# The last 192 rows of an expert's down product as tiles of 128 and 64 rows

## The chip, the cores and the metric

The kernel runs on one core of one Trainium2 chip. What counts is the device time of one execution, in microseconds (us). Shown are the median of three plain executions and, from one further execution, a profile with its own time.

## The reference

One layer of a diffusion backbone: a mixer (long convolution and attention) over 1024 tokens of 1024 channels, then a mixture of 16 experts in which each expert chooses its 128 tokens. The change lies in the expert stage. What is computed there, all in 32-bit floats:

```python
D_MODEL, SEQ, N_EXPERTS, D_EXPERT = 1024, 1024, 16, 2752      # cap = 2 * 1024 // 16 = 128 tokens per expert
xg = jax.vmap(lambda hb, ib: hb[ib])(h, idx)                  # 128 chosen tokens per expert
a = jnp.einsum("becd,edf->becf", xg, w_gate)
u = jnp.einsum("becd,edf->becf", xg, w_up)
y = jnp.einsum("becf,efd->becd", jax.nn.silu(a) * u, w_down)
y = y * gates[..., None]                                      # added into the output rows of the chosen tokens
```

An expert's three weight matrices hold 3 x 2752 x 1024 floats, 33.8 MB; all of them are read once.

## The kernel before, in words

**Blocks.** The 2752 hidden columns of an expert are taken in six blocks: five of 512 columns and a last one of 192 (`narrow`, b = 5). The program handles two experts in one pass, 12 blocks (`BLOCKS`, numbered n); pass 0 is written out, passes 1 to 7 are one loop (`over_experts`). For a block, TensorE computes the gate and the up product, ScalarE the SiLU of the gate (`sil`), VectorE its product with up (`hid`). TensorE transposes `hid` in tiles so that hidden columns lie on partitions (line 1167), and the down product adds tile after tile into two PSUM banks of 512 output columns (`down`), with the 128 tokens as the stationary operand's columns.

**Units.** Weights come in units of at most 2048 floats per partition (1 MB), 33 per expert: for a wide block two of gate, two of up, two of down, each of 12 matmuls; for the narrow block two of "both" (gate and up side by side, 384 columns) and one of down. A ring of 11 slots (`wring`) takes them; SyncE issues the load of a unit when the slot's previous unit has been used by TensorE (semaphore w_ps, lines 712 and 722).

**Two terms.** To keep the precision of 32-bit floats, each operand is split into a high part in TensorE's fast 32-bit format (fp32r) and a low part, the difference. ScalarE writes the high part of a unit into a ring of six slots (`hring`, line 1480), VectorE then the low part over the raw weights (`lring`, line 1941); the same is done for the transposed hidden tile (`hidT_hi` line 1492, `hidT_lo` line 1955). A product is three matmuls (`split3`, lines 303 to 305): high x high, high x low, low x high.

**The narrow block before.** Its 192 columns are two tiles of 96 rows. The down unit is one load of 96 partitions x 2 x 1024 floats; its product is two tiles x two halves x three matmuls, 12 matmuls of 96 rows and 512 columns.

**Order.** It is written out by hand and alike on all engines: while block n's gate and up units are multiplied, block n-1 is transposed, and its down units follow. Each engine works its instructions in order; ScalarE and VectorE run some units ahead of TensorE.

Two more places are spoken of below: line 871, an early stage that multiplies operands of 64 rows, among the matmuls of 128 rows of line 855; and the loads of `wo` (line 673), 64 partitions each, once into the lower and once into the upper half.

Of the kernel before, what the change touches and what calls it, by code (L numbers as in the profile page):

```python
# [7 lines left out]
P = 128  # L8
DM = 1024
# [20 lines left out]
FF = 2752  # L30
# [79 lines left out]
def build(nc, t, out):  # L110
# [14 lines left out]
    fp32, fp32r = mybir.dt.float32, mybir.dt.float32r  # L125
# [340 lines left out]
    FB = 512  # L466
# [50 lines left out]
    tile_rows = lambda b: width(b) // 2 if b == NB - 1 else P  # L517
    tiles = lambda b: width(b) // tile_rows(b)
# [10 lines left out]
    loads = lambda u: 2 if UNIT[u][0] == "both" else 1  # L529
    UNITS = len(UNIT)  # L530
    SKIPPED = UNIT.index(("down", -1, 0))
    w_base[SKIPPED % RW] -= 16
# [18 lines left out]
    def rows_of(kind, n):  # L551
        return tile_rows(BLOCKS[n][1]) if kind == "down" else P

    def landed(eng, i, u):

        slot = [16 * loads(m) for m in range(u % RW, UNITS, RW)]
        eng.wait_ge(w_in[u % RW], i * sum(slot) + (w_base[u % RW] + sum(slot[:u // RW + 1])))
# [4 lines left out]
    def _(sp):  # L562
# [153 lines left out]
        def load_down(i, n, h, u):  # L716

            ee, b = (-1, NB - 1) if n < 0 else BLOCKS[n]
            r, tn = tile_rows(b), tiles(b) // parts_of("down", n)
            need(sp, "w_ps", i * UNITS + (u - RW + 1))  # L720
            c0 = b * FB + h * tn * r
            sp.dma_start(wring[u % RW][0:r, 0:tn * DM].rearrange("p (j c) -> p j c", c=DM),
                         t["w_down"][0, bass.ds(i * 2 + ee, 1), c0:c0 + tn * r, :].squeeze(0).rearrange(
                             "(j p) c -> p j c", p=r)).then_inc(w_in[u % RW], 16)
# [114 lines left out]
    def _(pe):  # L839
# [318 lines left out]
        def hidden_transposes(i, n, b):  # L1158

            pe.wait_ge(S["hid_ok"], i * PAIR + (n + 1))  # L1160
            need(pe, "hlo_ok", i * PAIR + (n - 1))
            if b in (2, 3):
                e = i * 2 + (1 if n >= NB else 0)
                pe.wait_ge(S["xf_ok"], e * 2 + (b + 1))
            r = tile_rows(b)
            for j in range(tiles(b)):
                last = pe.transpose(bank[4 + n % 2][0:r, j * P:(j + 1) * P], hid[:, n % 2, j * r:(j + 1) * r], ident[:, :])  # L1167
            last.then_inc(S["hidT_ps"], 1)

        def down(i, n, b, h, u):  # L1170
            if h == 0:
                pe.wait_ge(S["hlo_ok"], i * PAIR + (n + 1))
                if b == 0:
                    need(pe, "ye_ok", i * 2 + (1 if n >= NB else 0))
            pe.wait_ge(S["lo_ok"], i * UNITS + (u + 1))
            r, tn = tile_rows(b), tiles(b) // parts_of("down", n)
            for jj in range(tn):
                j = h * tn + jj
                for half in (0, 1):
# [34 lines left out]
    def _(act):  # L1214
# [273 lines left out]
        def hidden_out(i, n, b):  # L1488
            act.wait_ge(S["hidT_ps"], i * PAIR + (n + 1))
            need(act, "w_ps", i * UNITS + (last_of("down", n - 2) + 1))  # L1490
            r, tn = tile_rows(b), tiles(b)
            act.activation(hidT_hi[0:r, n % 2, 0:tn, :], bank[4 + n % 2][0:r, 0:tn * P].rearrange("p (a b) -> p a b", b=P),  # L1492
                           ACT.Copy).then_inc(S["hidT_ok"], 1)
# [57 lines left out]
    def _(v):  # L1551
# [386 lines left out]
        def low_unit(i, kind, n, u):  # L1938
            c, r = columns(kind, n), rows_of(kind, n)
            v.wait_ge(S["hi_ok"], i * UNITS + (u + 1))  # L1940
            v.tensor_tensor(lring[u % RW][0:r, 0:c], wring[u % RW][0:r, 0:c], hring[u % RH][0:r, 0:c].bitcast(fp32),  # L1941
                            ALU.subtract).then_inc(S["lo_ok"], counts(i, u))

        def hidden(i, n, b):
# [5 lines left out]
            v.tensor_tensor(hid[:, n % 2, 0:w], sil[:, 0:w], up, ALU.mult).then_inc(S["hid_ok"], 1)  # L1950

        def low_hidden(i, n, b):
            r, tn = tile_rows(b), tiles(b)
# [66 lines left out]
```

## Time and profile before

| | |
|---|---|
| median of three runs | 2464.52 us (2457.05 to 2475.47) |
| the profiled execution's own time | 2467.76 us |
| its span, first to last instruction | 2466.0 us |
| mean granted clock of TensorE | 0.971 |
| busy: TensorE 93%, VectorE 73%, ScalarE 60%, GpSimd 16% | of the span |
| memory read 616 MB, written 21 MB | 258 GB/s over the span |

Busy time is the time in which an engine executes an instruction. Matmuls overlap, so what one costs in a row of them is the distance from start to start, not its duration. "PEld" is the loading of a matmul's stationary operand. A wait is the idle time of an engine just before an instruction, put down to whatever released it. The expert stage takes the last 1470 us or so of the span.

### The profile page before, as it was taken

To read this page: it belongs to the slowest core of one execution; us is meant where nothing else is said; L and a number is where in the kernel's file an instruction comes from. 1 tells how busy PE (TensorE), PEld (TensorE's weight loads), DVE (VectorE), ACT (ScalarE), POOL (GpSimd) and SP (SyncE) were. 2 spreads that over 40 slices of the span, in tenths; PEclk is the share of its full clock that TensorE was granted. 3 is DMA by queue.
4 is the path that set the end of the run, shared out by engine and by line. 5 is a ranking of instruction groups with operands and counts; after the bars stand their busy time and mean duration, and the time that the engine had idled before them with its cause. 6 is when DMAs were issued, how large, how long until landed. Compare 5 with 4: busy or idle time off the path is not lost.

```text
span 2466.0 us, 31089 instructions
## 1 busy us (share of the span) xinstructions
PE 2301.6 (93%) x10778; PEld 1801.5 (73%) x10778; DVE 1798.2 (73%) x1592; ACT 1468.1 (60%) x1549; POOL 391.2 (16%) x241
## 2 busy tenths in 40 slices
PE   7988999979998954999999999999999999999997
PEld 4367885556665853888888887888888887888886
DVE  5268345465554346898898897898898887898886
ACT  2154120256664343777777776777777776777775
POOL 0037002146561000010010010110110110110110
PEclk9999999989999976999999999999999999999999
DMA  7853204010001354999999999999999999999996
GB/s 254 309 194 106 69 26 168 9 37 1 0 1 52 120 187 175 359 384 377 362 385 369 370 382 359 382 370 370 384 372 374 379 368 369 382 366 365 375 363 218
DMA packets 313075, 646.70 MB, mean 262 GB/s; under 512 B 14968, under 2 KB 76924, under 8 KB 312354
## 3 DMA queue, kind: packets, MB, share of 16 engines
q1 hardware_dynamic: 305930, 622.85, 70.6%
q0 software_dynamic: 6176, 22.02, 3.2%
q8 instruction: 57, 0.93, 0.2%
q10 hardware_dynamic: 888, 0.70, 0.1%
q14 instruction: 24, 0.20, 0.0%
HBM read 616.16 MB, written 20.97 MB: 258 GB/s over the span
## 4 chain that ended last, share of the span: by engine, by line
issue 68%; PE 15%; POOL 8%; POOLq 4%; DMA 2%; DVE 1%; ACT 1%; ACTq 0%; DVEq 0%; SPq 0%
POOL prob L799 5%; PE psum L221 4%; PE psum L303 3%; PE psum L305 3%; PE psum L304 3%; POOLq L828 1%; POOL xg L813 1%; POOLq L830 1%; POOL out L831 1%; DMA wmod<-in_w_mod 1%; POOLq L775 1%; POOL rtmp L773 1%; PE psum L232 1%; POOLq L766 0%; PE psum L1036 0%
## 5 line engine op out<-in xcount | busy, mean ns | idle before, releaser
L1941 DVE TENSOR_TENSOR lring<-wring,hring 128x2048 fp32r<-128x2048 f32 (+1 forms) x528 | 1165.6, 2253 | 165.2 <-ACT hring L1480 164.7
L1480 ACT ACTIVATE hring<-wring 128x2048 fp32r<-128x2048 f32 (+1 forms) x528 | 960.8, 1893 | 73.7 <-DMA wring<-in_w_down 48.6
L303 PE MATMUL psum<-hring,xe_hi 128*128 128x512 f32 (+1 forms) x1408 | 553.2, 393 | 13.5 <-DVE lring L1941 8.8
L305 PE MATMUL psum<-hring,xe_lo 128*128 128x512 f32 (+1 forms) x1408 | 544.2, 387 | 0.0
L304 PE MATMUL psum<-lring,xe_hi 128*128 128x512 f32 (+1 forms) x1408 | 543.3, 386 | 0.0
L303 PEld LDWEIGHTS psum<-hring,xe_hi 128*128 128x128 f32 x1408 | 265.7, 189 | 63.5 <-DVE lring L1941 10.1
L305 PEld LDWEIGHTS psum<-hring,xe_lo 128*128 128x128 f32 x1408 | 265.5, 189 | 51.8
L304 PEld LDWEIGHTS psum<-lring,xe_hi 128*128 128x128 f32 x1408 | 266.3, 189 | 48.9
L303 PE MATMUL psum<-hring,hidT_hi 128*128 128x512 f32 (+1 forms) x704 | 275.1, 391 | 1.4 <-DVE hidT_lo L1955 1.4
L304 PE MATMUL psum<-lring,hidT_hi 128*128 128x512 f32 (+1 forms) x704 | 274.5, 390 | 0.0
L305 PE MATMUL psum<-hring,hidT_lo 128*128 128x512 f32 (+1 forms) x704 | 274.3, 390 | 0.0
L827 POOL TENSOR_TENSOR idx_out<-idx,zero_i 128x1 uint32<-128x1 uint32 x16 | 32.6, 2038 | 1343.2 <-DVE yb L1964 1343.2
L1492 ACT ACTIVATE hidT_hi<-psum 128x512 fp32r<-128x512 f32 x96 | 54.0, 562 | 282.4 <-PE psum L1167 282.3
L799 POOL TENSOR_TENSOR prob<-prob,prcp 128x1280 f32<-128x1280 f32 x64 | 148.9, 2339 | 159.8 <-DVE prcp L1834 158.9
L303 PEld LDWEIGHTS psum<-hring,hidT_hi 128*128 128x128 f32 (+1 forms) x704 | 132.2, 188 | 31.9 <-issue 2.0
L305 PEld LDWEIGHTS psum<-hring,hidT_lo 128*128 128x128 f32 (+1 forms) x704 | 132.1, 188 | 27.8
L304 PEld LDWEIGHTS psum<-lring,hidT_hi 128*128 128x128 f32 (+1 forms) x704 | 132.2, 188 | 26.6
L1410 ACT ACTIVATE probT<-psum 128x512 f32<-128x512 f32 x128 | 70.8, 596 | 79.4 <-PE psum L1052 79.3
L1830 DVE TENSOR_REDUCE nmax<-psum 128x1 f32<-128x1280 f32 x64 | 95.3, 1491 | 20.8 <-PE psum L1030 20.6
L1052 PE MATMUL psum<-ident,prob 128*128 128x128 f32 x640 | 95.5, 277 | 16.0 <-DVE probT L1825 7.7
L1052 PEld LDWEIGHTS psum<-ident,prob 128*128 128x128 f32 x640 | 72.6, 141 | 38.0 <-ACT probT L1410 15.0
L1029 PE MATMUL psum<-kT_hi,qT 128*128 128x512 f32 (+1 forms) x192 | 82.8, 432 | 5.7 <-ACT prob L1399 5.0
(288 smaller groups left out, 2857.2 us busy)
## 6 DMA issues: line engine op xcount, KB each, us to landing
wring<-in_w_gate SPq DMA_DIRECT2D x160, 1024.0 KB, 12.9
wring<-in_w_up SPq DMA_DIRECT2D x160, 1024.0 KB, 13.7
wring<-in_w_down SPq DMA_DIRECT2D x160, 1024.0 KB, 12.8
wmod<-in_w_mod SPq DMA_DIRECT2D x24, 1024.0 KB, 7.6
wring<-in_w_gate SPq DMA_DIRECT2D x32, 384.0 KB, 8.8
wring<-in_w_up SPq DMA_DIRECT2D x32, 384.0 KB, 8.8
wring<-in_w_down SPq DMA_DIRECT2D x16, 768.0 KB, 13.6
wh<-in_w_in SPq DMA_DIRECT2D x12, 512.0 KB, 4.4
```

The source lines that it names most:

```text
L221: last = pe.matmul(psum[:, :], fm[:, j, c:c + P], src[:, w, j * HYW:(j + 1) * HYW], start=(n == 0), stop=(n == len(mm) - 1))
L303: pe.matmul(ps, hi, w_hi, start=first, stop=False)
L304: pe.matmul(ps, hi, w_lo, start=False, stop=False)
L305: return pe.matmul(ps, lo, w_hi, start=False, stop=last)
L799: pool.tensor_tensor(prob[:, m, :], prob[:, m, :], prcp[:, m:m + 1].to_broadcast([P, KT * P]), ALU.mult).then_inc(S["pn_ok"], 1)
L1029: pe.matmul(ps, q, kT_hi[:, hh, a * P:z * P], start=True, stop=False)
L1052: last = pe.transpose(bank[6 + k % 2][:, (kt - a) * P:(kt - a + 1) * P], prob[:, b % 4, kt * P:(kt + 1) * P], ident[:, :])
L1410: last = act.activation(probT[:, b // 4 % 2, a:z, (b % 4) * P:(b % 4 + 1) * P], bank[6 + k % 2][:, 0:(z - a) * P].rearrange("p (a b) -> p ...
L1480: act.activation(hring[u % RH][0:r, 0:c], wring[u % RW][0:r, 0:c], ACT.Copy).then_inc(S["hi_ok"], counts(i, u))
L1492: act.activation(hidT_hi[0:r, n % 2, 0:tn, :], bank[4 + n % 2][0:r, 0:tn * P].rearrange("p (a b) -> p a b", b=P), ACT.Copy).then_inc(S["hi ...
L1830: v.tensor_reduce(nmax[:, s % 4:s % 4 + 1], psum[:, SET * (s % 2):SET * (s % 2) + KT * P], AX.X, ALU.max, negate=True).then_inc(S["mx_ok"], 1)
L1941: v.tensor_tensor(lring[u % RW][0:r, 0:c], wring[u % RW][0:r, 0:c], hring[u % RH][0:r, 0:c].bitcast(fp32), ALU.subtract).then_inc(S["lo_ok ...
```

## The change

The narrow block's 192 columns become a tile of 128 and a tile of 64 rows (`HALF` = 64).

- The hidden columns of the 64-row tile are written twice side by side (a second VectorE product of 64 columns), so that after the transposition both partition halves hold them.
- The down unit is loaded by two DMAs, 128 rows and 64 rows of 1024 floats.
- ScalarE writes the high part with two instructions (128 x 1024 and 64 x 1024). VectorE writes the low part of the 128-row tile into `lring` as before, and that of the 64-row tile into partitions 64 to 127 of `hring`, below its own high part.
- The product of the 64-row tile is then, per half of 512 output columns, one matmul of 128 rows (high hidden against high weights over low weights) and one of 64 rows (low hidden against high weights), in place of three. The 128-row tile keeps its three. In the built program the 64-row matmuls stand in a part of the array of 64 rows x 128 columns; those of 128 rows, and of 96 before, in the whole of 128 x 128.

The core of the diff:

```diff
             body(i)
 
     width = lambda b: FF - b * FB if b == NB - 1 else FB
-    tile_rows = lambda b: width(b) // 2 if b == NB - 1 else P
-    tiles = lambda b: width(b) // tile_rows(b)
+    HALF = FF % P
+    tiles = lambda b: -(-width(b) // P)
     BLOCKS = [(ee, b) for ee in (0, 1) for b in range(NB)]
     PAIR = len(BLOCKS)
     narrow = lambda n: BLOCKS[n][1] == NB - 1
...
         def load_down(i, n, h, u):
 
             ee, b = (-1, NB - 1) if n < 0 else BLOCKS[n]
-            r, tn = tile_rows(b), tiles(b) // parts_of("down", n)
+            tn = tiles(b) // parts_of("down", n)
             need(sp, "w_ps", i * UNITS + (u - RW + 1))
-            c0 = b * FB + h * tn * r
-            sp.dma_start(wring[u % RW][0:r, 0:tn * DM].rearrange("p (j c) -> p j c", c=DM),
-                         t["w_down"][0, bass.ds(i * 2 + ee, 1), c0:c0 + tn * r, :].squeeze(0).rearrange(
-                             "(j p) c -> p j c", p=r)).then_inc(w_in[u % RW], 16)
+            c0 = b * FB + h * tn * P
+            rows = lambda a, z: t["w_down"][0, bass.ds(i * 2 + ee, 1), a:z, :].squeeze(0)
+            if narrow(n):
+                sp.dma_start(wring[u % RW][:, 0:DM], rows(c0, c0 + P)).then_inc(w_in[u % RW], 16)
+                sp.dma_start(wring[u % RW][0:HALF, DM:2 * DM], rows(c0 + P, FF)).then_inc(w_in[u % RW], 16)
+                return
+            sp.dma_start(wring[u % RW][:, 0:tn * DM].rearrange("p (j c) -> p j c", c=DM),
+                         rows(c0, c0 + tn * P).rearrange("(j p) c -> p j c", p=P)).then_inc(w_in[u % RW], 16)
 
         def load_experts(i):
             for u, (kind, n, h) in enumerate(UNIT):
...
                 if b == 0:
                     need(pe, "ye_ok", i * 2 + (1 if n >= NB else 0))
             pe.wait_ge(S["lo_ok"], i * UNITS + (u + 1))
-            r, tn = tile_rows(b), tiles(b) // parts_of("down", n)
+            tn = tiles(b) // parts_of("down", n)
             for jj in range(tn):
                 j = h * tn + jj
                 for half in (0, 1):
                     cs = slice(jj * DM + half * 512, jj * DM + (half + 1) * 512)
-                    last = split3(pe, bank[6 + half][:, :], hidT_hi[0:r, n % 2, j, :], hidT_lo[0:r, n % 2, j, :],
-                                  hring[u % RH][0:r, cs], lring[u % RW][0:r, cs],
-                                  b == 0 and j == 0, b == NB - 1 and j == tiles(b) - 1)
+                    if narrow(n) and j == tiles(b) - 1:
+
+                        pe.matmul(bank[6 + half][:, :], hidT_hi[:, n % 2, j, :], hring[u % RH][:, cs],
+                                  start=False, stop=False)
+                        last = pe.matmul(bank[6 + half][:, :], hidT_lo[0:HALF, n % 2, j, :], hring[u % RH][0:HALF, cs],
+                                         start=False, stop=True)
+                    else:
+                        last = split3(pe, bank[6 + half][:, :], hidT_hi[:, n % 2, j, :], hidT_lo[:, n % 2, j, :],
+                                      hring[u % RH][:, cs], lring[u % RW][:, cs], b == 0 and j == 0, False)
             last.then_inc(S["w_ps"], 1)
 
         def experts(i):
...
             act.activation(xe_hi[:, slot, :, :], xf[:, :, :], ACT.Copy).then_inc(S["xehi_ok"], 1)
 
         def high_unit(i, kind, n, u):
-            c, r = columns(kind, n), rows_of(kind, n)
-            landed(act, i, u)
+            c = columns(kind, n)
+            landed(act, i, kind, n, u)
             need(act, "w_ps", i * UNITS + (u - RH + 1))
-            act.activation(hring[u % RH][0:r, 0:c], wring[u % RW][0:r, 0:c], ACT.Copy
-                           ).then_inc(S["hi_ok"], counts(i, u))
+            if kind == "down" and narrow(n):
+                act.activation(hring[u % RH][:, 0:DM], wring[u % RW][:, 0:DM], ACT.Copy)
+                last = act.activation(hring[u % RH][0:HALF, DM:c], wring[u % RW][0:HALF, DM:c], ACT.Copy)
+            else:
+                last = act.activation(hring[u % RH][:, 0:c], wring[u % RW][:, 0:c], ACT.Copy)
+            last.then_inc(S["hi_ok"], counts(i, u))
 
         def gate_unit(i, n, b):
             act.wait_ge(S["w_ps"], i * UNITS + (last_of("gate", n) + 1))
...
                             ).then_inc(S["xe_ok"], 1)
 
         def low_unit(i, kind, n, u):
-            c, r = columns(kind, n), rows_of(kind, n)
+            c = columns(kind, n)
             v.wait_ge(S["hi_ok"], i * UNITS + (u + 1))
-            v.tensor_tensor(lring[u % RW][0:r, 0:c], wring[u % RW][0:r, 0:c], hring[u % RH][0:r, 0:c].bitcast(fp32),
-                            ALU.subtract).then_inc(S["lo_ok"], counts(i, u))
+            if kind == "down" and narrow(n):
+
+                v.tensor_tensor(lring[u % RW][:, 0:DM], wring[u % RW][:, 0:DM], hring[u % RH][:, 0:DM].bitcast(fp32),
+                                ALU.subtract)
+                last = v.tensor_tensor(hring[u % RH][HALF:2 * HALF, DM:c], wring[u % RW][0:HALF, DM:c],
+                                       hring[u % RH][0:HALF, DM:c].bitcast(fp32), ALU.subtract)
+            else:
+                last = v.tensor_tensor(lring[u % RW][:, 0:c], wring[u % RW][:, 0:c], hring[u % RH][:, 0:c].bitcast(fp32),
+                                       ALU.subtract)
+            last.then_inc(S["lo_ok"], counts(i, u))
 
         def hidden(i, n, b):
             w = width(b)
...
             v.wait_ge(S["w_ps"], i * UNITS + (last_of("up", n) + 1))
             need(v, "hidT_ps", i * PAIR + (n - 1))
             up = bank[2 * (n % 2)][:, w:2 * w] if narrow(n) else bank[2 * (n % 2) + 1][:, 0:w]
-            v.tensor_tensor(hid[:, n % 2, 0:w], sil[:, 0:w], up, ALU.mult).then_inc(S["hid_ok"], 1)
+            last = v.tensor_tensor(hid[:, n % 2, 0:w], sil[:, 0:w], up, ALU.mult)
+            if narrow(n):
+
+                last = v.tensor_tensor(hid[:, n % 2, w:w + HALF], sil[:, w - HALF:w], up[:, w - HALF:w], ALU.mult)
+            last.then_inc(S["hid_ok"], 1)
 
         def low_hidden(i, n, b):
-            r, tn = tile_rows(b), tiles(b)
+            tn = tiles(b)
             v.wait_ge(S["hidT_ok"], i * PAIR + (n + 1))
-            v.tensor_tensor(hidT_lo[0:r, n % 2, 0:tn, :], bank[4 + n % 2][0:r, 0:tn * P].rearrange("p (a b) -> p a b", b=P),
-                            hidT_hi[0:r, n % 2, 0:tn, :].bitcast(fp32), ALU.subtract).then_inc(S["hlo_ok"], 1)
+            v.tensor_tensor(hidT_lo[:, n % 2, 0:tn, :], bank[4 + n % 2][:, 0:tn * P].rearrange("p (a b) -> p a b", b=P),
+                            hidT_hi[:, n % 2, 0:tn, :].bitcast(fp32), ALU.subtract).then_inc(S["hlo_ok"], 1)
 
         def result(e, i, u):
 
```

On TensorE, at the down product of the first narrow block of a pass. Before, the second tile (its two halves), followed by the gate product of a later block (`xe_hi`):

```order
L303 MATMUL psum<-hring_191,hidT_hi 128x512
L304 MATMUL psum<-lring_183,hidT_hi 128x512
L305 MATMUL psum<-hring_191,hidT_lo 128x512
L303 MATMUL psum<-hring_191,hidT_hi 128x512
L304 MATMUL psum<-lring_183,hidT_hi 128x512
L305 MATMUL psum<-hring_191,hidT_lo 128x512
L303 MATMUL psum<-hring_192,xe_hi 128x512
L304 MATMUL psum<-lring_184,xe_hi 128x512
```

With the change, from the same place:

```order
L1184 MATMUL psum<-hring_191,hidT_hi 128x512
L1186 MATMUL psum<-hring_191,hidT_lo 128x512
L1184 MATMUL psum<-hring_191,hidT_hi 128x512
L1186 MATMUL psum<-hring_191,hidT_lo 128x512
L303 MATMUL psum<-hring_192,xe_hi 128x512
L304 MATMUL psum<-lring_184,xe_hi 128x512
```

Six matmuls became four; lines 1184 (128 rows) and 1186 (64 rows) alternate, and the unit that comes next follows as before.

On VectorE, from the first unit after the narrow block's gate and up products to the one after its down unit. Before:

```order
L1941 TENSOR_TENSOR lring_179<-wring_168,hring_193 128x2048
L1950 TENSOR_TENSOR hid<-sil,psum 128x192
L1941 TENSOR_TENSOR lring_180<-wring_169,hring_194 128x2048
L1941 TENSOR_TENSOR lring_181<-wring_170,hring_195 128x2048
L1941 TENSOR_TENSOR lring_182<-wring_171,hring_190 128x2048
L1941 TENSOR_TENSOR lring_183<-wring_172,hring_191 96x2048
L1955 TENSOR_TENSOR hidT_lo<-psum,hidT_hi 96x256
L1941 TENSOR_TENSOR lring_184<-wring_173,hring_192 128x2048
```

With the change:

```order
L1959 TENSOR_TENSOR lring_179<-wring_168,hring_193 128x2048
L1969 TENSOR_TENSOR hid<-sil,psum 128x192
L1972 TENSOR_TENSOR hid<-sil,psum 128x64
L1959 TENSOR_TENSOR lring_180<-wring_169,hring_194 128x2048
L1959 TENSOR_TENSOR lring_181<-wring_170,hring_195 128x2048
L1959 TENSOR_TENSOR lring_182<-wring_171,hring_190 128x2048
L1954 TENSOR_TENSOR lring_183<-wring_172,hring_191 128x1024
L1956 TENSOR_TENSOR hring_191<-wring_172,hring_191 64x1024
L1978 TENSOR_TENSOR hidT_lo<-psum,hidT_hi 128x256
L1959 TENSOR_TENSOR lring_184<-wring_173,hring_192 128x2048
```

One more product `hid` of 64 columns stands ahead of the second gate unit, and the low part of the down unit is two instructions of half the width. Their places among the units are the same.

## Rows read from the trace of the kernel before

**Rows 1.** Timeline of GpSimd, each expert's scatter: start, us, engine, line, [idle before <-releaser].

```profile
1349.90 2.16 POOL L827 TENSOR_TENSOR idx_out<-idx,zero_i 128x1 uint32<-128x1 uint32 x1 [82.00 <-DVE yb L1964]
...
1442.02 2.16 POOL L827 TENSOR_TENSOR idx_out<-idx,zero_i 128x1 uint32<-128x1 uint32 x1 [81.94 <-DVE yb L1964]
...
1540.43 2.16 POOL L827 TENSOR_TENSOR idx_out<-idx,zero_i 128x1 uint32<-128x1 uint32 x1 [88.21 <-DVE yb L1964]
```

**Rows 2.** Busy time by stretch: us, each engine's busy time (instructions), clock, DMA share, GB/s.

```profile
510.00:512.00 2.00, 2.00 (x7) 1.61 (x7) 1.93 (x7) 0.00 (x0) 0.00 (x0) 0.50 1.04 229
1551.00:1640.00 89.00, 89.00 (x414) 74.42 (x413) 78.26 (x47) 65.68 (x53) 6.25 (x3) 1.00 1.05 373
1686.00:1694.00 8.00, 8.00 (x37) 6.59 (x36) 5.79 (x6) 7.92 (x7) 0.00 (x0) 1.00 1.05 388
1696.00:1702.00 6.00, 6.00 (x36) 5.71 (x35) 4.03 (x3) 0.98 (x3) 0.00 (x0) 1.00 1.04 233
```

**Rows 3.** Waits of the expert stage: us in total, times, longest us.

```profile
ACT hring L1480 <- DMA wring<-in_w_down: 48.6, 44, 4.0
...
PE psum L303 <- DVE lring L1941: 8.5, 2, 4.5
```

**Rows 4.** A long wait: the low part on VectorE, TensorE's matmul behind it.

```profile
1513.37 2.29 DVE L1941 TENSOR_TENSOR lring<-wring,hring 128x2048 fp32r<-128x2048 f32 x1 [3.21 <-ACT hring L1480]
...
1520.88 0.79 PE L303 MATMUL psum<-hring,xe_hi 128*128 128x512 f32 x1 [4.50 <-DVE lring L1941]
```

**Rows 5.** Last expert: a low part on VectorE, and TensorE's first use of it.

```profile
2401.60 2.29 DVE L1941 TENSOR_TENSOR lring<-wring,hring 128x2048 fp32r<-128x2048 f32 x1 [1.28 <-ACT hring L1480]
...
2406.01 0.39 PE L303 MATMUL psum<-hring,xe_hi 128*128 128x512 f32 x1
```

**Rows 6.** A narrow down unit's load on SyncE.

```profile
1691.55 0.34 SPq L722 DMA_DIRECT2D wring<-in_w_down  x1
```

**Rows 7.** TensorE's timeline: a narrow down product's first and last matmul, the next unit's first.

```profile
1810.11 0.40 PE L303 MATMUL psum<-hring,hidT_hi 96*128 96x512 f32 x1
...
1812.63 0.39 PE L305 MATMUL psum<-hring,hidT_lo 96*128 96x512 f32 x1
1812.86 0.40 PE L303 MATMUL psum<-hring,xe_hi 128*128 128x512 f32 x1
```

**Rows 8.** Timeline of TensorE and its weight loads at switches between 128 and 64 rows.

```profile
34.64 0.72 PE L855 MATMUL psum<-ident 128*128 128x128 f32 x5
...
35.09 0.28 PE L855 MATMUL psum<-ident 128*128 128x128 f32 x1
35.29 0.30 PEld L871 LDWEIGHTS psum<-fw3m,fsin 64*128 64x128 f32 x4
...
35.83 0.60 PE L871 MATMUL psum<-fw3m,fsin 64*128 64x512 f32 x2
...
36.35 0.38 PE L855 MATMUL psum<-ident 128*128 128x128 f32 x1
...
57.55 1.88 PE L221 MATMUL psum<-vdif,fwd 128*128 128x512 f32 x4
```

**Rows 9.** Lines of VectorE and ScalarE, expert stage: xcount, busy us, mean ns, idle before.

```profile
L1935 DVE TENSOR_TENSOR xe_lo<-xf,xe_hi 128x1024 fp32r<-128x1024 f32 x15 | 18.3, 1218 | 0.0
...
L1950 DVE TENSOR_TENSOR hid<-sil,psum 128x192 f32<-128x192 f32 x15 | 5.2, 348 | 0.8 <-ACT sil L1486 0.8
...
L1480 ACT ACTIVATE hring<-wring 96x2048 fp32r<-96x2048 f32 x15 | 28.6, 1904 | 0.0
L1474 ACT ACTIVATE xe_hi<-xf 128x1024 fp32r<-128x1024 f32 x15 | 15.9, 1062 | 1.2
```

**Rows 10.** Timelines behind a narrow block: low parts (VectorE), and TensorE's first use of one.

```profile
1798.33 2.29 DVE L1941 TENSOR_TENSOR lring<-wring,hring 128x2048 fp32r<-128x2048 f32 x1
...
1801.69 0.39 PE L303 MATMUL psum<-hring,xe_hi 128*128 128x512 f32 x1
...
1804.93 2.28 DVE L1941 TENSOR_TENSOR lring<-wring,hring 96x2048 fp32r<-96x2048 f32 x1
```

More of the change, by code:

```diff
@@ L528, in build @@
             for h in range(parts_of(kind, m))]
-    loads = lambda u: 2 if UNIT[u][0] == "both" else 1
+    transfers = lambda kind, n: 2 if narrow(n) else 1
+    loads = lambda u: transfers(*UNIT[u][:2])
     UNITS = len(UNIT)
     SKIPPED = UNIT.index(("down", -1, 0))
-    w_base[SKIPPED % RW] -= 16
+    w_base[SKIPPED % RW] -= 16 * loads(SKIPPED)
     counts = lambda i, u: 2 if isinstance(i, int) and i == 0 and u == SKIPPED - 1 else 1
@@ L549, in columns, with landed @@
         return DK // 2 * width(b) * (2 if kind == "both" else 1)
-    def rows_of(kind, n):
-        return tile_rows(BLOCKS[n][1]) if kind == "down" else P
-    def landed(eng, i, u):
+    def landed(eng, i, kind, n, u):
         slot = [16 * loads(m) for m in range(u % RW, UNITS, RW)]
-        eng.wait_ge(w_in[u % RW], i * sum(slot) + (w_base[u % RW] + sum(slot[:u // RW + 1])))
+        eng.wait_ge(w_in[u % RW], i * sum(slot) + (w_base[u % RW] + sum(slot[:u // RW]) + 16 * transfers(kind, n)))
     block = ctx.enter_context(nc.Block())
@@ L1164, in hidden_transposes @@
                 pe.wait_ge(S["xf_ok"], e * 2 + (b + 1))
-            r = tile_rows(b)
             for j in range(tiles(b)):
-                last = pe.transpose(bank[4 + n % 2][0:r, j * P:(j + 1) * P], hid[:, n % 2, j * r:(j + 1) * r], ident[:, :])
+                last = pe.transpose(bank[4 + n % 2][:, j * P:(j + 1) * P], hid[:, n % 2, j * P:(j + 1) * P], ident[:, :])
             last.then_inc(S["hidT_ps"], 1)
@@ L1490, in hidden_out @@
             need(act, "w_ps", i * UNITS + (last_of("down", n - 2) + 1))
-            r, tn = tile_rows(b), tiles(b)
-            act.activation(hidT_hi[0:r, n % 2, 0:tn, :], bank[4 + n % 2][0:r, 0:tn * P].rearrange("p (a b) -> p a b", b=P),
+            tn = tiles(b)
+            act.activation(hidT_hi[:, n % 2, 0:tn, :], bank[4 + n % 2][:, 0:tn * P].rearrange("p (a b) -> p a b", b=P),
                            ACT.Copy).then_inc(S["hidT_ok"], 1)
@@ L1949, in hidden @@
             up = bank[2 * (n % 2)][:, w:2 * w] if narrow(n) else bank[2 * (n % 2) + 1][:, 0:w]
-            v.tensor_tensor(hid[:, n % 2, 0:w], sil[:, 0:w], up, ALU.mult).then_inc(S["hid_ok"], 1)
+            last = v.tensor_tensor(hid[:, n % 2, 0:w], sil[:, 0:w], up, ALU.mult)
+            if narrow(n):
+                last = v.tensor_tensor(hid[:, n % 2, w:w + HALF], sil[:, w - HALF:w], up[:, w - HALF:w], ALU.mult)
+            last.then_inc(S["hid_ok"], 1)
         def low_hidden(i, n, b):
-            r, tn = tile_rows(b), tiles(b)
+            tn = tiles(b)
             v.wait_ge(S["hidT_ok"], i * PAIR + (n + 1))
-            v.tensor_tensor(hidT_lo[0:r, n % 2, 0:tn, :], bank[4 + n % 2][0:r, 0:tn * P].rearrange("p (a b) -> p a b", b=P),
-                            hidT_hi[0:r, n % 2, 0:tn, :].bitcast(fp32), ALU.subtract).then_inc(S["hlo_ok"], 1)
+            v.tensor_tensor(hidT_lo[:, n % 2, 0:tn, :], bank[4 + n % 2][:, 0:tn * P].rearrange("p (a b) -> p a b", b=P),
+                            hidT_hi[:, n % 2, 0:tn, :].bitcast(fp32), ALU.subtract).then_inc(S["hlo_ok"], 1)
         def result(e, i, u):
```

## The prediction

> **What bounds the kernel now.** The change lies in the expert stage alone, so I read that stage first by its period. GpSimd's scatter comes once per expert: from 1349.90 to 1442.02 is 92.1 us, the next 98.4 us [rows 1]. The table by stretch shows TensorE busy for all of 89 us, with 414 matmuls, while VectorE has 78 and ScalarE 66 [rows 2]. In the list of waits TensorE waits for the low parts of weights only twice in the stage, 8.5 us together [rows 3]. One of these lies in the long period: the low part was finished at 1513.37 + 2.29 = 1515.7, the matmul behind it came at 1520.9, after 4.5 us of idleness [rows 4]. So it was no shortage of weights, but a stall of TensorE's own; its cause I leave open, as nothing in the change touches it. **TensorE's sequence of matmuls sets the time**, and a change counts by what it does to the distances between their starts.
>
> **Close behind stands the loading.** The DMA engines are busy all the time (share 1.05) at 373 GB/s over an expert [rows 2]. ScalarE waits for a landing of down weights 44 times [rows 3]. In the last expert a low part is ready at 2401.60 + 2.29 = 2403.9 and used at 2406.0 [rows 5]: 2.1 us to spare. The narrow down unit slows the loads most: it is issued at 1691.55 [rows 6], and from 1696 to 1702 the rate is 233 GB/s against 388 ahead of it [rows 2].
>
> **The change, part by part.** TensorE, *removed*: two of the 12 matmuls in each narrow down product. Their distance is (1812.63 - 1810.11)/11 = 0.229 us [rows 7]. 32 x 0.229 = **7.3 us less**.
>
> TensorE, *added*: nothing by count, but the 64-row matmuls stand in a part of the array, 64 x 128, where those of 96 and 128 rows take all of it. Per expert they alternate: 128, 64, 128, 64, then the next unit. That is four switches, two in and two out; the last product has only three, so 63 in all. The stage of before has none: behind its 96-row matmuls the next unit follows after 0.23 [rows 7]. The nearest rows with 64 are those of line 871, run between 128-row matmuls of line 855. The latter start 0.11 apart ((0.72 - 0.28)/4), but from the last one at 35.09 to the first weight load of line 871 are 0.20 us: 0.09 of waiting. Out again: matmuls of 512 columns in that format start 0.43 apart ((1.88 - 0.59)/3 on line 221, a duration of 0.59 being that of the last), but from the last 64-row one at 35.83 to the next 128-row one are 0.52, again 0.09. That next one shows 0.38 in place of 0.28 [rows 8], 0.10 more, since its weights were not loaded ahead; I put the same on the way in. So a switch costs about 0.2 us in either direction. 63 x 0.2 = **12.6 us more**, on the path, since TensorE has nothing else to do meanwhile.
>
> The bounds of this term: 0 per switch, as behind the 96-row matmuls [rows 7]; a gain is excluded, as a 64-row matmul still streams 512 columns. Above, 0.39: the whole 0.52 from one start to the next in place of 0.23, plus the 0.10 [rows 8]; that is 24.6 us. I take 0.2, because lines 855 and 871 make the very same change of rows, only in the other number format.
>
> A rule of the Trainium skill speaks for the lower bound: "TensorE: Matmul & The Clock Gate", Part 2, step by step, says of the loading of weights that its time goes by columns and that the number of rows does not matter; by that alone the sum would be -7.3 us. Another speaks against the change: the Trainium skill's "TensorEngine Tiling (Array Packing)", Key Properties, says that a change of the tiling mode drains the engine; by that the sum is the one below, and lines 855 and 871 agree with it [rows 8].
>
> ScalarE: one instruction of 96 x 2048 (1904 ns) becomes two of 1024; at 1062 ns for 128 x 1024 [rows 9] that is 0.2 us more per expert. VectorE: 2.28 us [rows 10] becomes two of 1024, 1218 ns each [rows 9]: 0.16 more, and the second product of 64 columns, which 348 ns for 192 columns bound from above [rows 9]. All this is hidden by the spare time between low part and matmul: the second gate unit behind a narrow block, which the new product delays, is ready at 1798.33 + 2.29 = 1800.6 and used at 1801.69, 1.07 us to spare [rows 10], of which at most 0.35 goes; the down unit is ready at 1804.93 + 2.28 = 1807.2 and used at 1810.1 [rows 7, 10], 2.9 to spare, of which 0.7 goes. Were this cover gone, TensorE would wait for the difference once per expert. Behind the changed instructions the two queues hold the next block's units, which lose the same few tenths. The transposes stay two.
>
> SyncE: one more DMA per expert, 0.34 us to issue [rows 6], hidden by SyncE's waits for free slots. The transfer itself: the 128-row part is 512 KB, 1.35 us at 388 GB/s; for 64 partitions the early loads of `wo` (line 673) went at 229 GB/s [rows 2], so 256 KB take 1.14 us, 0.5 more than at the full rate. Now the six slowed microseconds lose 6 x (388 - 233)/388 = 2.4 us. So I expect some 2 us of relief per expert for the loads. While TensorE is the bound that does not show in the time, only in fewer waits of ScalarE. Its bounds are none (rival 2) and the same loss once more (rival 3).
>
> **Sum**: -7.3 + 12.6 = **+5.3 us** on the profiled execution's own 2467.76 us: 2473.1. That execution lies 3.2 us above the median of 2464.52, so on the median's footing I predict **2470 us**: no change that can be told, with the sign of a small loss. One per cent is 24.6 us, about what a measurement of this kernel can tell from no change.
>
> **Rivals.**
> 1. *The switch is free in this number format*, as it is for 96 rows: -7.3 us, **2457**. For it: the rows of line 871 come from another format, in an early stage. Against it: the pause there comes both in and out, by the same amount. The first of the two rules above would give this case.
> 2. *The switch is free, but the loads get no relief*: TensorE gains on them until the 2.1 us are used up, and the rest of the 7.3 comes back as waits: **2462**. For it: 64 partitions load slowly too [rows 2]. Against it: the slow stretch of the 96-row load is longer than its bytes explain at either rate (768 KB at 229 GB/s are 3.4 us of the six). The Trainium skill's "SBUF — State Buffer", Door 1, states that partitions 0 to 63 reach only half of the ports; by that, 96 and 128 + 64 rows put the same bytes on the fuller half, and the loads would stay as they are, which is this case. The 229 GB/s agree with the half rate [rows 2].
> 3. *Slower: the two loads clog twice.* If the split load slows its neighbours for another six microseconds per expert, 2.4 us are lost in each, 38 us in 16. The loads take over once they cost more than (2.1 + 5.3)/16 = 0.46 us per expert, and then set the time: 2464.5 - 2.1 + 38 = **2500**. For it: the DMA engines are never idle. Against it: the 128-row part is like all other loads.
> 4. *The switch costs its upper bound*: 24.6 - 7.3 = +17.3, **2482**.
>
> The stalls at 4.5 us are a matter of their own, 6.2 us of period each [rows 1]; one more or fewer moves any of these cases by that much.
>
> **How the numbers follow.** Chances: forecast 60%, rival 1 20%, rival 2 6%, rival 3 4%, rival 4 7%, and 3% for stalls that change by more than one. The predicted time is the forecast's. The range goes from 2453, rival 1 less most of a stall, to 2481, where rival 4 begins; outside lie rival 3, the stalls and about half of rival 4. Faster by over 1% (under 2440) needs rival 1 and three stalls fewer: 2%. Slower by over 1% (over 2489) is rival 3 and a little of rival 4: 5%. Within 1%: 93%.
>
> **What would show each step.** Periods of about 92.5 us between scatters away from the stalls (forecast), 91.7 (rival 1); around each 64-row matmul starts about 0.4 us apart in place of 0.23, with weight loads that no longer lie over the matmul before; ScalarE's waits for down landings well under 48.6 us, and a rate well above 233 GB/s where the narrow down unit is loaded (relief), or TensorE waiting for low parts more than twice (rivals 2 and 3). I am wrong if the 64-row matmuls follow at 0.23, or if low parts come late.

## The result, and the profile after

The changed kernel takes 2523.96 us (median of 6 runs, 2519.67 to 2526.61); the kernel before, run beside it, takes 2470.18 us. The ratio is 1.0217, with a 95% interval of 1.0198 to 1.0235: **slower by 2.2%**, where 2470 us and no telling change were forecast. The profiled execution has a span of 2517.8 us against 2466.0, so 51.8 us have to be found.

The scatter's period finds them, as the prediction read it. Here is GpSimd's timeline of the changed kernel (start, us, engine, line, idle before); it answers to [rows 1].

```profile
1361.10 2.16 POOL L829 TENSOR_TENSOR idx_out<-idx,zero_i 128x1 uint32<-128x1 uint32 x1 [92.87 <-DVE yb L1987]
...
1453.39 2.16 POOL L829 TENSOR_TENSOR idx_out<-idx,zero_i 128x1 uint32<-128x1 uint32 x1 [82.10 <-DVE yb L1987]
...
1555.97 2.16 POOL L829 TENSOR_TENSOR idx_out<-idx,zero_i 128x1 uint32<-128x1 uint32 x1 [92.39 <-DVE yb L1987]
```

One period is 92.3 us, the next 102.6. Of the 15 periods six are long (102.3 to 103.1), eight take 92.28 or 92.48, and the last, at the end of the stage, takes 80.5 (80.3 before). The kernel before had only two long ones (98.4 and 98.1). TensorE's timeline shows where such a period is lost.

```profile
1527.42 0.39 PE L304 MATMUL psum<-lring,hidT_hi 128*128 128x512 f32 x1
1527.65 0.39 PE L305 MATMUL psum<-hring,hidT_lo 128*128 128x512 f32 x1
1535.77 0.79 PE L303 MATMUL psum<-hring,xe_hi 128*128 128x512 f32 x1 [7.73 <-issue]
```

The first row behind the gap is the first matmul of a pass of TensorE's expert loop (two experts a pass, seven passes, so six jumps back). All six jumps show it: 1332, 1528, 1723, 1917, 2112 and 2307 us. Here and below a gap is the distance from the start of the matmul ahead of it to the next start: 8.1 to 8.4 us, where 0.23 is usual. The list of waits calls it "issue", time in which nothing that the profile shows was waited for:

```profile
PE psum L303 <- issue: 47.2, 6, 8.0
...
PEld psum L1186 <- issue: 9.5, 32, 0.4
```

In the table by stretch (us; busy time of PE, PEld, DVE, ACT, POOL with instruction counts; clock, DMA share, GB/s) the pass start then costs some more: TensorE was idle for nearly all of 1528 to 1535, its granted clock was 0.50 (1.2 GHz, the lower of its two levels) from 1536 to 1540, and from 1541 on 1.00 again. So each long period costs 10.1 us for a gap of 8.2.

```profile
1520.00:1527.00 7.00, 7.00 (x38) 6.18 (x37) 3.13 (x3) 4.84 (x5) 0.00 (x0) 1.00 1.05 384
1528.00:1535.00 7.00, 0.04 (x1) 0.00 (x0) 7.00 (x4) 4.30 (x4) 0.00 (x0) 0.64 0.94 365
1536.00:1540.00 4.00, 4.00 (x10) 3.13 (x11) 0.70 (x1) 0.00 (x0) 0.00 (x0) 0.50 0.00 0
1541.00:1560.00 19.00, 19.00 (x85) 14.93 (x84) 13.24 (x9) 13.42 (x11) 3.64 (x2) 1.00 0.97 338
```

**The sum.** Taken over 92.48, the six long periods cost 60.4 us. The two of the kernel before cost 12.1 over 92.2. That is +48.3. The ordinary period went from 92.155 (mean of 92.2 and 92.11) to 92.38 (mean of 92.48 and 92.28): 0.225 x 15 periods = +3.4. Together +51.7 of the 51.8 us.

The page's list of DMA queues (packets, MB, share) points to the cause. Before, the queue of kind "instruction" that feeds TensorE had 57 packets, after 94:

```profile
q8 instruction: 57, 0.93, 0.2%
```

```profile
q8 instruction: 94, 1.54, 0.3%
```

Each packet is 16 KB and comes once TensorE has gone some 256 instructions further. The kernel before fetched nothing in the pass from 1332 to 1516 us, and nine packets in the pass from 1516 to 1701, which began with one of its two stalls. The changed kernel fetches nine in every pass behind a jump back. So I read that the loop's code stays on the engine in one kernel for most passes, and never in the other.

**Where the loop lies.** Counted in the built programs (two instructions per matmul: its weight load and itself), the loop has 1806 before and 1798 after. There are four fewer ahead of it, since the first pass is written out and contains one narrow product. The records of TensorE's register instructions, which the page doesn't count, show where the border between two fetched blocks runs. They are the loop's first three (start us, line), behind the last matmul's start:

```
changed kernel    matmul 1527.65 | L513 1530.19 | L1151 1530.30 | L1152 1535.68
kernel before     matmul 1515.99 | L513 1520.58 | L1149 1520.69 | L1150 1520.78
```

In the changed kernel there are two waits: one for the block with the loop's first two instructions, and then 5.4 us for the next block. So the loop begins two instructions ahead of a border, and with 1798 instructions reaches into **nine** blocks of 256. Four instructions later, as in the kernel before, it begins two behind a border and reaches into **eight** (2 + 1806 = 1808, under 2048). The Trainium skill's "Runtime: NRT & Kernel Launch", Instruction fetch mechanics, gives TensorE's instruction memory as 2048 instructions, a FIFO refilled in blocks of 256. By that size eight blocks would stay and nine would not, and the runs below agree. The same section states that a taken branch out of "the current 2-page window" has to wait for a fetch; by that every jump back of this loop would wait. Four of the six in the kernel before did not and fetched nothing, so here the measurement decides.

### The profile page after: what moved, and what is told of

Read it like the earlier page. It is cut to its first block, busy times and chain, and to the rows that moved or that the text cites. A ratio compares the mean times of both kernels' runs of the same rounds, so it can differ in the third digit from the quotient of the medians.

```text
span 2517.8 us, 31117 instructions
## 1 busy us (share of the span) xinstructions
PE 2315.2 (92%) x10746; PEld 1801.7 (72%) x10746; DVE 1803.4 (72%) x1624; ACT 1461.3 (58%) x1565; POOL 391.2 (16%) x241
## 4 chain that ended last, share of the span: by engine, by line
issue 69%; PE 15%; POOL 8%; POOLq 4%; DMA 2%; DVE 1%; ACT 1%; ACTq 0%; DVEq 0%; SPq 0%
POOL prob L801 5%; PE psum L221 4%; PE psum L303 3%; PE psum L304 3%; PE psum L305 3%; POOLq L830 1%; POOL xg L815 1%; POOLq L832 1%; POOL out L833 1%; POOLq L777 1%; PE psum L232 1%; POOL rtmp L775 1%; DMA wmod<-in_w_mod 1%; POOLq L768 0%; PE psum L1038 0%
## 5 line engine op out<-in xcount | busy, mean ns | idle before, releaser
L1959 DVE TENSOR_TENSOR lring<-wring,hring 128x2048 fp32r<-128x2048 f32 (+1 forms) x512 | 1129.1, 2251 | 174.3 <-ACT hring L1491 174.3
L1491 ACT ACTIVATE hring<-wring 128x2048 fp32r<-128x2048 f32 (+1 forms) x512 | 923.7, 1894 | 17.7 <-PE psum L305 13.5
L304 PEld LDWEIGHTS psum<-lring,xe_hi 128*128 128x128 f32 x1408 | 268.1, 190 | 48.6
L303 PE MATMUL psum<-hring,hidT_hi 128*128 128x512 f32 x672 | 261.6, 389 | 1.4 <-DVE hidT_lo L1978 1.4
L305 PE MATMUL psum<-hring,hidT_lo 128*128 128x512 f32 x672 | 261.7, 390 | 0.0
L304 PE MATMUL psum<-lring,hidT_hi 128*128 128x512 f32 x672 | 261.7, 389 | 0.0
L303 PEld LDWEIGHTS psum<-hring,hidT_hi 128*128 128x128 f32 x672 | 126.2, 188 | 27.8 <-DVE hidT_lo L1978 2.1
L305 PEld LDWEIGHTS psum<-hring,hidT_lo 128*128 128x128 f32 x672 | 126.1, 188 | 26.3
L304 PEld LDWEIGHTS psum<-lring,hidT_hi 128*128 128x128 f32 x672 | 126.1, 188 | 25.8
L1978 DVE TENSOR_TENSOR hidT_lo<-psum,hidT_hi 128x512 fp32r<-128x512 f32 x96 | 61.5, 641 | 57.5 <-ACT hidT_hi L1503 57.2
```

Of the source, the lines that this page charges most:

```text
L303: pe.matmul(ps, hi, w_hi, start=first, stop=False)
L304: pe.matmul(ps, hi, w_lo, start=False, stop=False)
L305: return pe.matmul(ps, lo, w_hi, start=False, stop=last)
L1491: last = act.activation(hring[u % RH][:, 0:c], wring[u % RW][:, 0:c], ACT.Copy)
L1959: last = v.tensor_tensor(lring[u % RW][:, 0:c], wring[u % RW][:, 0:c], hring[u % RH][:, 0:c].bitcast(fp32), ALU.subtract)
L1978: v.tensor_tensor(hidT_lo[:, n % 2, 0:tn, :], bank[4 + n % 2][:, 0:tn * P].rearrange("p (a b) -> p a b", b=P), hidT_hi[:, n % 2, 0:tn, :]. ...
```

## The experiments

Theory A: the place of the code sets the stalls. Rival theory B: they come from what the changed loop does. Four shifts test this, with one edit ahead of the loop of the changed kernel. Two waits that are already met make one instruction, so N is 2 for a shift of one (and 4, 24, 56 and 128 for 2, 12, 28 and 64).

```
+        for _ in range(N):
+            pe.wait_ge(S["slots_ok"], 1)
         over_experts(pe, experts)
```

### One instruction later

> The changed kernel with one instruction more on TensorE (a wait that is already met) ahead of the expert loop, so that the loop's code begins one instruction later. Counted from the program, with two instructions for each product, the loop has 1798 instructions, and the trace puts a border of the 256-instruction (16 KB) fetches behind its second one; so it reaches into nine such blocks, where the loop before (1806, two instructions behind a border) reaches into eight. Theory A (place of the code: nine blocks do not stay, eight do): one instruction moves the border to behind the first, nine blocks still, so six waits of about 8.2 us and a span of 2518 us, within 8. Theory B (the waits come from what the changed loop does, at whatever place): 2518 us too.

Measured (one execution): 2523.44 us, span 2521.5, six gaps of 8.3 to 8.7 us. The border moved as counted: the long wait now stands behind the loop's first instruction, not its second.

```
shifted by one    matmul 1334.64 | L513 1337.20 | L1151 1343.02 | L1152 1343.12
```

### Two instructions later

> The changed kernel with two instructions more on TensorE ahead of the expert loop (waits that are already met): the loop now begins on a border of the 256-instruction fetches and reaches into eight blocks. Theory A (place of the code): the waits at the start of a pass go, but for none to two as in the kernel before. Each pass start costs 10.2 us now (scatter period 102.5 against 92.3), so six fewer are 61 us: span 2457 us, or 2469 with two waits of the kind before (6.2 us each); time against the kernel before between 0.994 and 1.002. Theory B (what the changed loop does): two instructions change nothing, 2518 us and a ratio of 1.02.

Measured: 2463.26 us against 2473.3 for the kernel before, ratio 0.9961 (0.9944 to 0.9977), span 2461.8. There is no gap at any pass start, all periods but the last lie between 92.28 and 92.49, and the instruction queue carried 39 packets in place of 94:

```profile
q8 instruction: 39, 0.64, 0.1%
```

**One met instruction more than in the run above takes 60 us away.** Theory B falls: nothing that the loop does has changed. And the changed kernel is now ahead of the kernel before, if by 0.4% only.

### The kernel before, pushed over the border

In the first expert's narrow product of the kernel before, one of the three matmuls of a tile is left out, twice:

```
+                    if isinstance(i, int) and i == 0 and narrow(n) and j == 0:
+                        pe.matmul(bank[6 + half][:, :], hidT_hi[0:r, n % 2, j, :], hring[u % RH][0:r, cs],
+                                  start=False, stop=False)
+                        pe.matmul(bank[6 + half][:, :], hidT_lo[0:r, n % 2, j, :], hring[u % RH][0:r, cs],
+                                  start=False, stop=False)
+                        continue
```

> The kernel before, with two matmuls left out of the first narrow down product (the high hidden by low weight product of one tile, for the first expert alone): TensorE has four instructions fewer ahead of the loop, so the loop of 1806 begins two instructions ahead of a border and reaches into nine blocks, with nothing else of the change. Theory A (place of the code): six long waits at pass starts of about 8 us, 10.2 us of period each, in place of two at 6.2 us: 2466 + 61 - 12 = 2515 us of span. Theory B (what the changed loop does): 2466 us, within 8.

Measured (one execution): 2519.65 us, span 2517.8. Two matmuls *fewer* cost 46 us, with the stalls of the changed kernel:

```profile
PE psum L303 <- issue: 47.9, 6, 8.2
```

So the change's own work is not needed for the loss. What it did was to take four instructions from ahead of the loop. One thing these runs do not separate: in all three kernels that reach into nine blocks the loop begins one or two instructions ahead of a border, so two fetches are waited for in a row. What nine blocks cost with that border further on, no run shows.

### How far into the eighth block

> The changed kernel with 64 instructions more on TensorE ahead of the expert loop: eight blocks, and the loop's end lies 68 instructions into the eighth, where it lies 16 into it in the kernel before. Theory A (only the number of blocks counts): as the shift by two, 2457 to 2469 us. Theory A2 (the block behind the loop is fetched ahead while the eighth runs, and pushes out the first): one missing block at each of six pass starts, about 6.2 us each as in the kernel before, so 2457 + 37 = 2494 us. Theory B: 2518 us.

Measured (one execution, as in the next two runs): 2479.9 us, span 2478.0: six gaps of 2.8 to 2.95 us. Theory A2 has the number right and the size wrong; I had taken the gaps of the kernel before (4.4 and 4.9). The wait list names VectorE, which had finished long before, as it did for the kernel before [rows 3]:

```profile
PE psum L303 <- DVE lring L1961: 14.8, 6, 2.6
```

The instruction queue shows a packet at 1326.4 us, shortly after TensorE entered the eighth block, and the next at 1333.1, as the last matmul ahead of the jump started. I read this as A2 does: the ninth block was fetched ahead, and the first was gone. From there each pass fetches nine blocks again (93 packets in all, where the nine-block kernels have 93 and 94), but only the first of them is waited for. So the number of packets does not tell what a jump costs.

> The changed kernel with 12 instructions more on TensorE ahead of the expert loop: eight blocks, and the loop's end lies 16 instructions into the eighth, as in the kernel before (6 in the shift by two, without any wait; 68 in the shift by 64, with a wait of 2.85 us at each of six pass starts). Theory A2 (the ninth block is fetched ahead once TensorE is in the eighth, and pushes out the first): at 16 it is a matter of time, so one to four of the six pass starts wait, as in the kernel before: 2461 to 2480 us of span. Theory A (only the number of blocks counts, and the shift by 64 has another reason): no wait, 2457 to 2462 us.

Measured: 2462.16 us, span 2460.2, no gap, 39 packets. A2's one to four waits missed: 16 instructions into the eighth block gave none here, and two of six in the profiled execution of the kernel before.

> The changed kernel with 28 instructions more on TensorE ahead of the expert loop: eight blocks, the loop's end 32 instructions into the eighth (6 and 16: no wait; 68: 2.85 us at each of six pass starts; 16 in the kernel before: two of six). Theory A2 (the ninth block is fetched ahead some way into the eighth): if that way is under 32, six waits and about 2478 us of span; if it is over 32, none and about 2461 us. Either says only where the border lies; a wait at some passes and not at others would say that it is a matter of time and not of place.

Measured: 2468.85 us, span 2466.9, and gaps at two of the six jumps, 2.83 and 4.39 us. So between 6 and 68 instructions it is a matter of time. Behind the shorter gap the fetch ahead was 2.0 us older than the fetch for the jump (1514.6 and 1516.6), behind the longer 0.3 us (1705.5 and 1705.8). The kernel before has its two packets 0.8 and 1.1 us apart, with gaps of 4.9 and 4.4. Waiting behind a fetch that has just begun would explain the longer gaps; that is a reading, and no run tests it. Why TensorE comes late enough at one jump and not at another stays open, and so does whether the number of such jumps changes from one execution to the next.

### Without any jump

In both kernels TensorE's stage is written out; the other engines keep their loops.

```
-        over_experts(pe, experts)
+        for i in range(NE // 2):
+            experts(i)
```

> The kernel before with TensorE's expert stage written out, eight passes one behind the other in place of one pass and a loop; the other engines keep their loops. Theory A (code that jumps back to a block that is gone): no jump, so no waits at the start of a pass. Each of the two cost 6.2 us of period: 2466.0 - 12.3 = 2453.7 us of span. Theory C, on top of A (the loads come next): in the kernel before the weights landed earlier and earlier ahead of their conversion only thanks to the two waits, by about 93.7 us of loads an expert against 92.15 of TensorE; without them the last experts wait for weights, and the span is 2456 to 2464 us. Theory B (the loop has no part in the waits): 2466 us.

> The changed kernel with TensorE's expert stage written out in the same way. Theory A: no waits at the start of a pass, the period is 92.4 us throughout, as in the run shifted by two: 2517.8 - 61 = 2457 us of span, within 5. Against the kernel before written out it shows what the change itself costs: 0.23 us of period an expert, 3.5 us in all, if the loads hide there; less or nothing if the kernel before is held by its loads (theory C). Theory B: 2518 us.

The changed kernel does what was expected: 2463.3 us, ratio 0.9964 (0.9951 to 0.9976), span 2463.8, all periods but the last 92.28 to 92.49, although 79 packets are fetched: in straight code the fetches cost nothing.

The kernel before does not: 2476.63 us, ratio **1.0025** (1.0011 to 1.004), span 2476.4. Its two stalls are gone and it is no faster. Theory C has the direction right, but the loss is larger than its 2456 to 2464 of span. Periods up to the fifth are 92.0 to 92.3, then they go up to 96.3, and ten matmuls start 0.8 to 2.4 us behind the one before. The list of waits (us in total, times, longest) shows ScalarE waiting for weights:

```profile
ACT hring L1481 <- DMA wring<-in_w_down: 105.7, 102, 4.1
ACT hring L1481 <- DMA wring<-in_w_up: 63.9, 76, 3.6
...
PE psum L303 <- DVE hidT_lo L1956: 13.7, 12, 2.0
...
ACT hring L1481 <- DMA wring<-in_w_gate: 7.1, 12, 0.7
```

That is 177 us of waiting where the kernel before has 61 (48.6 of them for down weights [rows 3]); VectorE, late by it, hands on its low hidden late. **The kernel before stands at its loads' limit, and its own two stalls gave the loads time to catch up.** The kernel before with six stalls (two matmuls left out) bears this out: ScalarE waits for no weights there. With both kernels written out, so without those stalls, the change is worth 13 us.

### The narrow load as it was

The changed kernel, written out, with the old shape of the transfer (and ScalarE's and VectorE's first narrow instruction on 96 rows, so that the narrow tile's product is not the reference's):

```
-                sp.dma_start(wring[u % RW][:, 0:DM], rows(c0, c0 + P)).then_inc(w_in[u % RW], 16)
-                sp.dma_start(wring[u % RW][0:HALF, DM:2 * DM], rows(c0 + P, FF)).then_inc(w_in[u % RW], 16)
+                sp.dma_start(wring[u % RW][0:96, 0:2 * DM].rearrange("p (j c) -> p j c", c=DM),
+                             rows(c0, FF).rearrange("(j p) c -> p j c", p=96)).then_inc(w_in[u % RW], 16)
```

> The changed kernel with TensorE's expert stage written out, and the narrow down unit loaded as in the kernel before: one transfer of 96 rows with two of its rows each, in place of 128 and 64 rows. Its conversions keep their number and columns and touch 96 rows in place of 128, so what the narrow tile computes is not the reference's; matmuls, their order and their number stay. Theory C (the 96-row load is what holds the kernel before written out): ScalarE waits for weights again, some 180 us against none, TensorE waits for low parts about ten times, and the period grows from 92.4 towards 93.5 in the later experts: 2470 to 2478 us of span against 2463.8. Rival (what the change saves is not the load's shape but the order or the number of TensorE's instructions): 2464 us, within 4, and hardly any wait for weights.

Measured: 2471.44 us, ratio 0.9996 (0.9981 to 1.0011), span 2469.8, just under Theory C's range and outside the rival's. ScalarE waits for weights again, 149 us in all, and six matmuls, from 1836 us on, start 1.0 to 2.9 us behind the one before:

```profile
ACT hring L1492 <- DMA wring<-in_w_down: 78.4, 84, 4.1
ACT hring L1492 <- DMA wring<-in_w_up: 54.4, 63, 4.4
...
PE psum L303 <- DVE hidT_lo L1979: 11.1, 9, 2.5
...
ACT hring L1489 <- DMA wring<-in_w_down: 8.4, 6, 1.7
ACT hring L1492 <- DMA wring<-in_w_gate: 8.1, 14, 1.4
```

With the split load that kernel's list has no wait for weights at all. So the load's shape is worth 0.0032 of the ratio, 8 us. The other 7 us between this run and the kernel before written out are not accounted for by any run (by the intervals of the ratios, either part could be some 5 us more or less); TensorE's work differs in the switches and the two matmuls.

### Without the switch of tiling

The second matmul of the 64-row tile runs over the whole array, in the changed kernel written out:

```
-                        last = pe.matmul(bank[6 + half][:, :], hidT_lo[0:HALF, n % 2, j, :], hring[u % RH][0:HALF, cs],
+                        last = pe.matmul(bank[6 + half][:, :], hidT_lo[:, n % 2, j, :], hring[u % RH][:, cs],
```

> The changed kernel with TensorE's expert stage written out, and the second matmul of the 64-row tile over the whole array: low hidden on both halves against high and low weights, in place of low hidden on 64 rows against high weights. As many instructions, no change of array mode; it adds the product of the two low parts. Theory of the prediction (a change of array mode costs 0.15 to 0.2 us): starts around that tile 0.23 us apart in place of 0.37 and 0.43, 0.68 us less an expert, 10.9 us in all: 2457 - 10.9 = 2446 us of span; ratio to the kernel before 0.988 to 0.993. Rival (the low-hidden product is slow for another reason, or the loads become the bound at 92 us an expert): 2452 to 2457 us.

Measured: 2456.34 us, ratio 0.9946 (0.993 to 0.9962), span 2450.8: the fastest version, but short of the theory's 2446 and 0.988 to 0.993 (the rival had a span of 2452 to 2457). TensorE's timeline first of the changed kernel, then of this one:

```profile
1447.99 0.39 PE L1184 MATMUL psum<-hring,hidT_hi 128*128 128x512 f32 x1
1448.31 0.50 PE L1186 MATMUL psum<-hring,hidT_lo 64*128 64x512 f32 x1
1448.74 0.49 PE L1184 MATMUL psum<-hring,hidT_hi 128*128 128x512 f32 x1
1449.16 0.50 PE L1186 MATMUL psum<-hring,hidT_lo 64*128 64x512 f32 x1
1449.59 0.50 PE L303 MATMUL psum<-hring,xe_hi 128*128 128x512 f32 x1
```

```profile
1803.81 0.39 PE L1184 MATMUL psum<-hring,hidT_hi 128*128 128x512 f32 x1
1804.03 0.39 PE L1186 MATMUL psum<-hring,hidT_lo 128*128 128x512 f32 x1
1804.26 0.39 PE L1184 MATMUL psum<-hring,hidT_hi 128*128 128x512 f32 x1
1804.48 0.39 PE L1186 MATMUL psum<-hring,hidT_lo 128*128 128x512 f32 x1
1804.71 0.39 PE L303 MATMUL psum<-hring,xe_hi 128*128 128x512 f32 x1
```

Four steps take 1.60 us with switches (0.32, 0.43, 0.42, 0.43) and 0.90 without, which is the expected 0.7. But the period fell by 0.33 only, from 92.38 to 92.05. The other half comes back 11 us later, as TensorE's timeline and then VectorE's show:

```profile
1815.86 0.39 PE L305 MATMUL psum<-hring,xe_lo 128*128 128x512 f32 x1
1816.37 0.50 PE L303 MATMUL psum<-hring,hidT_hi 128*128 128x512 f32 x1
```

```profile
1809.03 6.69 DVE L1960 TENSOR_TENSOR lring<-wring,hring 128x2048 fp32r<-128x2048 f32 x3
1815.63 0.69 DVE L1979 TENSOR_TENSOR hidT_lo<-psum,hidT_hi 128x512 fp32r<-128x512 f32 x1
```

The low hidden ends at 1816.32, behind three low parts in VectorE's queue, and TensorE starts 0.51 or 0.61 us behind the matmul before in place of 0.23, once per expert. The switches had hidden that VectorE is late there. The loads come close again too: ScalarE waits 22.1 us for down weights, where the run with the switches has no such wait.

## Why the prediction was wrong

**The step that failed** is the one in the first part on the long wait: the stall of 4.5 us was told apart from a shortage of weights, rightly, and then its cause was left open "as nothing in the change touches it". It is the sentence on which the outcome hung. The change touches it by its count of instructions: two matmuls fewer ahead of the loop moved the loop's start over a border of the fetched blocks. So the case came to which 3% were given, "stalls that change by more than one", and the range missed it: six stalls of 10.1 us in place of two of 6.0 lie far outside. That "one more or fewer moves any of these cases by that much" was wrong in size as well: 10.1 us against 6.2. Rival 3, the only one that ended nearly as slow, rests on another mechanism, and no load clogged. What could have been read: both stalls stood at the first matmul of a pass of the loop, and packets of the instruction queue stood at both, and at none of the four jumps back that went without a stall. That was enough to call the stalls a matter of code, and to count where the new loop lies.

**TensorE's sum** held. The forecast had 12.6 us for 63 switches at 0.2 us. In the changed kernel the 63 steps took 10.8 us over 0.227 each, 0.17 apiece; less 7.3 that is +3.5, and the ordinary periods show +3.4 (92.38, forecast about 92.5). So rivals 1 and 2, the free switch, fell, and so did rival 4's 0.39. The way in from a 128-row matmul behind another of its kind cost less (0.32) than the other three (0.43).

**The cover on ScalarE and VectorE** held too: in the changed kernel TensorE waits for no low part of weights. It was thinner than I said, as the last experiment shows: less than 0.7 us of it was left at the next block's low hidden, a place that I had not looked at.

**The relief of the loads** came, and somewhat smaller than forecast. In the run shifted by two, which keeps step with the kernel before, the stretch of [rows 2] with 233 GB/s reads (columns as above):

```profile
1696.00:1702.00 6.00, 6.00 (x35) 5.71 (x35) 3.91 (x3) 1.11 (x3) 0.00 (x0) 1.00 1.01 366
```

Only two microseconds ahead of it are slow (256 GB/s). Over all eight, 1694 to 1702, the rate is 338 against 274 GB/s: 512 KB more, or 1.3 us at 388 GB/s, where some 2 were forecast. It is enough: weights that landed 16.5 us ahead of the first gate unit's conversion at the second expert and 7.0 at the last, in the kernel before, land 16.6 and 13.9 us ahead. The Trainium skill's "SBUF — State Buffer", Door 1, states that partitions 0 to 63 reach only half of the ports; by that the loads would have stayed as they were (rival 2). Here 128 and 64 rows are faster than twice 96, and the measurement decides. "While TensorE is the bound that does not show in the time" was true of the kernel before only with its stalls.

## What to carry to other kernels

Where an engine stops at the first instruction of a loop's pass and the list of waits says "issue", or names an engine that had long been done, look at the packets of the instruction queue and count the loop's instructions: here place and length decided, and an edit that only took instructions away cost 2%. A loop near the limit is judged at more than one place, or written out, before the edit itself is judged. And a stall that one takes away may have been what kept another resource, here the loads, from being the bound.

## What the runs showed of the hardware

- A loop of TensorE that reaches into eight blocks of 256 instructions ran passes without any fetch. At nine, begun one or two instructions ahead of a border, it fetched nine blocks a pass, with gaps of 8.1 to 8.7 us at each jump back (10.1 us of period in the changed kernel, with the clock at 0.50 behind the gap).
- With eight blocks, how far the loop's end lies in the last one counts: 6 instructions gave no wait, 68 one of 2.85 us at each jump, 32 waits at two of six jumps, and 16 at two of six in one kernel and at none in another. Ahead of the fetch for each of these jumps stood one more packet, by 0.3 to 7.4 us, which I read as the ninth block fetched ahead.
- Straight code of some 14,000 TensorE instructions was fetched at 16 KB per 27 us or so, and the changed kernel's matmuls show no gap by it.
- A change between 128-row and 64-row fp32r matmuls of 512 columns cost 0.09 or 0.20 us per step on the way in and 0.20 on the way out.
